# Decode attention: page gathers released after five of eight scoring sub-blocks, and a scoring step that waits for that step's page groups

### What is the reference?

```python
def _mla_sample(q_lat, q_rope, c_kv_new, k_r_new, cache_ckv, cache_kr, layer, page_table, w_uv):
    ...
    def one_seq(args):
        pt, ql, qr, cn, kn = args
        ckv = jnp.concatenate([cache_ckv[layer, pt].reshape(past, KV_LORA), cn], axis=0)
        kr = jnp.concatenate([cache_kr[layer, pt].reshape(past, ROPE_DIM), kn], axis=0)
        return _latent_attention(ql[None], qr[None], ckv[None], kr[None], q_pos, k_pos)[0]

def _latent_attention(q_lat, q_rope, ckv, kr, q_pos, k_pos):
    scores = (jnp.einsum("bqhc,btc->bhqt", q_lat, ckv)
              + jnp.einsum("bqhr,btr->bhqt", q_rope, kr)).astype(jnp.float32) * MLA_SCALE
    mask = k_pos[None, :] <= q_pos[:, None]
    scores = jnp.where(mask, scores, NEG_INF)
    p = jax.nn.softmax(scores, axis=-1).astype(ckv.dtype)
    return jnp.einsum("bhqt,btc->bqhc", p, ckv)
```

### Which lines change?

A new semaphore counts steps of which five of the eight sub-blocks have been scored, and GpSimd waits for it in place of `scored`. At the start of a scoring TensorE also waits until the page groups n+4 to n+7, those gathered in the step before, have landed.

```diff
+        mostly_scored = sem("mostly_scored")
...
                     pe.wait_ge(keys_done, n // 2 + 2)
+                    for y in range(max(n + S, NAT), min(n + 2 * S, NG)):
+                        pe.wait_ge(raw_in[y % NAT], 16 * (y // NAT + 1))
                 for d in part:
                     for f in range(2):
                         for i in range(4):
                             rows = slice(32 * i, 32 * (i + 1))
-                            pe.matmul(cols(i, f), q_rows[rows, b % 2, d, :],
+                            last = pe.matmul(cols(i, f), q_rows[rows, b % 2, d, :],
                                              kT[rows, x:x + S, 2 * f:2 * f + 2, d, :], start=(d == 0), stop=False,
                                              tile_position=(32 * i, f * R))
+                    if d == NB - 4:
+                        last.then_inc(mostly_scored, 1)
...
             for n in range(-S, NG, S):
                 for x in range(n + G, n + G + S):
                     if NAT <= x < NG:
-                        pool.wait_ge(scored, n // S + 1)
+                        pool.wait_ge(mostly_scored, n // S + 1)
                         pool.wait_ge(pv_done, x - NAT + 1)
                         gather_pages(nc, a, e, x)
```

### What did one profiled run look like?

One profiled execution on the slowest core, in us unless ns is written; L12 is line 12 of the kernel. 1 busy time (PEld: TensorE's weight loads), 2 busy tenths in 40 slices (PEclk: granted clock), 3 DMA queues, 4 the chain that ended last, 5 costly groups with the idle time before them and its releaser, 6 DMA issues.

```text
span 1449.7 us, 28032 instructions
## 1 busy us (share of the span) xinstructions
PE 1388.7 (96%) x11192; PEld 1215.7 (84%) x11192; DVE 835.2 (58%) x1615; ACT 515.7 (36%) x1102; POOL 244.9 (17%) x193
## 2 busy tenths in 40 slices
PE   7999999999988889898999999999999999999997
PEld 7998977777655555565899999999999999999885
DVE  3384357676667445445575676664444445567745
ACT  4322466665452222224424333443333343113100
POOL 3110046774632334410100000000000000000000
PEclk9999999999999879899999999999999999999999
DMA  6552020002463445649413113133333327452722
GB/s 243 187 164 87 1 88 1 1 1 65 128 235 97 156 139 178 202 143 368 143 44 90 45 45 90 45 90 97 106 99 117 94 93 272 167 197 72 263 87 73
DMA packets 108437, 174.37 MB, mean 120 GB/s; under 512 B 14002, under 2 KB 77298, under 8 KB 107028
## 3 DMA queue, kind: packets, MB, share of 16 engines
q1 hardware_dynamic: 98068, 136.92, 29.0%
q0 software_dynamic: 10240, 35.66, 7.3%
HBM read 138.49 MB, written 34.06 MB: 119 GB/s over the span
## 4 chain that ended last, share of the span: by engine, by line
PE 52%; DVE 0%; issue 0%; ACT 0%; DVEq 0%
PE ps L2462 35%; PE ps L2493 10%; PE ps L2527 6%; PE ps L2513 0%; DVE p_h L2835 0%; DVE p_h L2838 0%; DVE p_stats L2822 0%; DVE p_h L2818 0%; PE ps L2503 0%; DVE p_mv L2829 0%; ACT p_rt L2610 0%; DVE p_rs L2833 0%; DVE p_stats L2827 0%; DVE p_stats L2826 0%; DVE p_ve L2831 0%
## 5 line engine op out<-in xcount | busy, mean ns | idle before, releaser
L2462 PE MATMUL ps<-p_x,p_w 128*128 128x272 f32 x4032 | 506.7, 289 | 1.1 <-PEq L1993 0.7
L2462 PEld LDWEIGHTS ps<-p_x,p_w 128*128 128x128 f32 x4032 | 506.4, 188 | 1.4 <-issue 1.4
L2493 PE MATMUL ps<-p_uh,p_w 128*128 128x352 f32 (+1 forms) x576 | 141.9, 327 | 0.0
L987 POOL TENSOR_SCALAR p_pr<-p_pr,p_rec 128x896 f32<-128x896 f32 (+3 forms) x64 | 109.7, 1724 | 140.7 <-DVE p_rec L951 140.3
L2712 DVE TENSOR_TENSOR p_w<-p_sum,p_w 128x512 fp32r<-128x512 f32 x94 | 64.9, 691 | 117.8 <-ACT p_w L1920 117.7
L1535 PE MATMUL ps<-p_kT,p_q_rows 32*64 32x256 f32 x2048 | 105.6, 456 | 26.2 <-issue 21.5
L1535 PEld LDWEIGHTS ps<-p_kT,p_q_rows 32*64 32x64 f32 x2048 | 64.6, 158 | 61.8 <-issue 56.2
L1920 ACT ACTIVATE p_w<-p_wr 128x512 fp32r<-128x512 f32 x96 | 60.1, 626 | 131.4 <-PE ps L2493 76.0
L2493 PEld LDWEIGHTS ps<-p_uh,p_w 128*128 128x128 f32 x576 | 101.8, 188 | 0.0
L1032 DVE STREAM_TRANSPOSE p_kT<-p_rawc 128x1024 f32<-128x1024 f32 x64 | 77.7, 1233 | 39.0 <-DMA p_rawc<-cache_ckv,p_rows 37.8
L2493 PE MATMUL ps<-p_ul,p_w 128*128 128x352 f32 (+1 forms) x288 | 94.4, 328 | 0.0
(11 more groups left out here) (338 smaller groups left out, 2477.9 us busy)
## 6 DMA issues: line engine op xcount, KB each, us to landing
p_wr<-w_in SPq DMA_DIRECT2D x48, 512.0 KB, 3.6
g_kept<-p_slots SPq DMA_DIRECT2D x48, 272.0 KB, 2.5
p_ring<-g_kept SPq DMA_DIRECT2D x16, 544.0 KB, 4.9
p_x<-x_kept SPq DMA_DIRECT2D x6, 1088.0 KB, 7.7
t_kept<-p_t_raw SPq DMA_DIRECT2D x16, 272.0 KB, 2.4
p_x<-t_kept SPq DMA_DIRECT2D x4, 1088.0 KB, 9.1
p_gy<-g_kept SPq DMA_DIRECT2D x8, 544.0 KB, 5.8
p_xs<-x_prompt SPq DMA_DIRECT2D x8, 512.0 KB, 4.3
```

Of the source, the lines that this page charges most:

```text
L987: nc.gpsimd.tensor_scalar(pr[:, n % PR, 0:w], pr[:, n % PR, 0:w], rec[:, n % PR:n % PR + 1], None, ALU.mult).then_inc(normed, 1)
L2462: last = pe.matmul(ps[:, lo + z, 0:PW], w[:, q % NW, part, t, :], v[:, t, z * PW:(z + 1) * PW], start=(i in STARTS and t == 0 and n == 0), ...
L2493: last = pe.matmul(ps[:, BANK_OF[g % 8], 0:tn], w[:, q % NW, part, t, :], v[:, t0:t0 + tn], start=(t == 0 and z == 0), stop=(t == KH - 1 a ...
```

### How long did it take before?

| | before |
|---|---|
| time, median of three | 1453.04 us |
| profiled execution: its time, its span | 1451.6 us, 1449.7 us |
| TensorE busy | 1388.7 us (96%) |
| decode scoring (L1535) on TensorE: busy, idle before, of that "issue" | 105.6 us, 26.2 us, 21.5 us |
| gathers of latent pages (L1057), GpSimd: busy, idle before | 65.1 us, 132.8 us |
| mean granted TensorE clock | 0.979 |

### Faster or slower?

The edit cost 0.92% of the run time.

The changed kernel took 1466.68 us (median of ten runs, 1458.23 to 1473.95) against 1453.14 us for the kernel before, measured beside it (ten runs, 1447.78 to 1458.43). The ratio is 1.0092, with a 95% interval of 1.0067 to 1.0117: slower by 13.5 us, where 15 us less was forecast.

The account below looks back on a forecast made before the run. The gathers were taken to hold up TensorE: 2.0 us saved by early release, less 1.0 us or less for the wait, net 1.0 to 1.8 us in each of eleven bursts, 11 to 20 us; forecast 1438 us, range 1426 to 1451.

Parts of the forecast that it names:

- the early release: Decode loop: releasing the burst after 80 of 128 scoring matmuls takes 48 matmuls and 16 rotary ones out, 2.0 us.
- what the wait takes away: Start of scoring: the wait costs 32 matmuls slipped in before landing, 1.0 us, less what stalled slices would have cost.
- a stall that the wait would only rename: TensorE before the landing: some 3 us of idle in the wait replaces stalls lying in the same place.
- what ends the loop: Decode loop: scoring ends, gathers go out, gathers land, the rest of scoring runs; next burst 17.0 us after this one.
- scoring without traffic: TensorE in the decode: without traffic, 98 scoring matmuls take 3.03 us, 31 ns each.
- that landing 9.5 us after the first gather: Burst from 528.86 us: last landing put at 538.3 us, 5.5 us after its issue, about 9.5 after the first.
- the way to the other side: Scoring behind the wait: clock drops to 0.50, value products end late; about 1.8 us lost per step, 1457 us; slower 0.12.
- value products that end after the landing: Decode steps: expected to stay ahead of the landing and hidden; ending after it was part of the 1457 us case.
- The rival that the traffic of the early gathers does the harm: Theory B before the experiments: early release moves traffic onto scoring's end and value products; release alone 1455 us or above.

### Why was the prediction wrong?

**Main cause.** TensorE's wait for the last of four landings costs more than the early release of the gathers gives. With the early release alone the kernel took 1421.63 us, 31.0 us less than the kernel before. With the wait alone it took 1485.24 us, 32.6 us more. With both it took 1466.68 us, so on top of the early release the wait costs 45 us. A sum of the two single effects would come out 1.6 us above the kernel before, and the measured difference is 13.5 us.

**The wrong step: what the wait takes away.** The prediction priced the wait at 1.0 us a step, for the 32 scoring matmuls that the kernel before slipped in ahead of the landing, and took the idle of some 3 us in that place for a stall that the wait would only rename. Compared with the kernel that has the early release alone, the wait moved the start of the scoring from 7.75 to 11.19 us behind the first gather, and lengthened what follows by another 0.55 us: 4.0 us a step, four times the price. The stall was read off a schedule in which scoring started 4.0 us after the first gather, in the thick of the traffic. Once the release is early, scoring starts 7.75 us after it of itself: 7.0 and 8.5 us in turn, at 8.5 behind an idle of 1.1 to 1.6 us that VectorE's transposes of the rotary keys ended. The first 64 matmuls took 3.9 us in five of the six steps that started at 7.0 us and 2.2 us in those that started at 8.5, without a gap of more than 0.25 us between them. Behind the wait the same 64 took 3.72 us in the step shown, because the clock was at its lower level. The wait bought nothing in speed.

**The wrong step under it: what ends the loop.** The prediction had the scoring hang on the last landing ("scoring ends, gathers go out, gathers land, the rest of the scoring runs"). No data dependence says so: the groups that are landing are needed one step later. Nor did the kernel before behave so: in each of its eleven bursts the last gap of more than 0.25 us in TensorE's scoring ended at least 1.4 us before the last landing. The row that the prediction took for scoring without traffic, 98 matmuls in 3.03 us from 554.48 us on, began 1.5 us before that burst's last landing at 555.95 us. This is the window over it in the kernel before (busy us and count of TensorE, its weight loads, VectorE, ScalarE and GpSimd, then the granted clock, the DMA share and GB/s):

```profile
554.00:556.00 2.00, 1.52 (x57) 1.51 (x63) 1.84 (x6) 0.00 (x0) 0.00 (x0) 1.00 0.63 234
```

In nine of the eleven bursts the gaps ended 8.6 to 8.7 us after the first gather, about 1.0 us after GpSimd had finished its last gather instruction of the burst. What holds TensorE up in that stretch is not shown; the share of the DMA engines alone it is not, since with the early release matmuls ran without such gaps at a share of 1.00.

With the early release alone the last landing comes 11.1 us after the first gather, and the next scoring starts 3.3 us before it. It was the change's wait that made the landing a limit. The prediction also put that landing 9.5 us after the first gather, from the fall of the DMA share in one step; over ten steps it is 10.8 us in the kernel before and 11.0 us in the changed one.

**Right in direction, too small: the early release.** It was priced at 2.0 us a step from 48 scoring and 16 rotary matmuls. Alone it shortened the step from 16.11 to 12.91 us, 3.2 us. I take the other 1.2 us for the gaps and the clock drops that went with scoring in the thick of the traffic. The granted clock between 440 and 650 us rose from 0.87 to 0.99, the idle marked "issue" ahead of the scoring matmuls fell from 21.5 to 2.5 us, and that ahead of their weight loads from 56.2 to 29.0 us. How much belongs to each was not separated. The prediction also let the whole burst go out early; the last of its four gathers could not, since it waits for a value product behind the scoring. It came 5.4 us after the first where it was 4.0.

**The clock was named as the way to the other side, and was part of it.** The prediction gave 1457 us for a clock that drops behind each idle wait and value products that end after the landing. The second did not happen: TensorE had done them, and stood idle for 1.8 to 5.4 us before each of the eleven scorings. The clock does drop: to 0.50 after an idle of 4.36 us, and 64 matmuls then took 3.72 us, not 1.98. But it dropped about as much in the kernel before: between 440 and 650 us its mean was 0.87 there and 0.88 in the changed kernel. What the wait threw away is the clock that the early release alone would have kept (0.99). With matmuls put into the idle the kernel took 1453.97 us, 12.7 us less than the changed kernel, and its mean clock over the span was 0.994, against 0.977. So of the wait's 45 us some 13 to 16 are the clock, the upper figure an estimate from the 1.42 us by which scoring and what follows it became shorter in a step. The other 29 to 32 us are the late start itself. The Trainium skill, "TensorE: Matmul & The Clock Gate", section "Why this matters for your kernels", warns that idle gaps between bursts of matmuls throw the array back to its lower clock; this trace agrees. The late start is a cost beside it: with the idle filled, the kernel was still 32.3 us slower than the one that does not wait.

**The rival that the traffic of the early gathers does the harm is excluded**, by the 31.0 us that the early release alone gained. A wait for three of the four groups took 1430.26 us: giving up the last landing returns 36.4 of the 45 us. It starts the scoring 2.2 us sooner, and the clock was at its upper level in eight of eleven steps, against one.

### What carries over to other kernels?

A stall seen while transfers run is the price of working there in that schedule, and no proof that waiting for the transfers is cheaper: move the transfers first, and look at where the work then falls. A wait on data that nobody needs yet makes a hidden transfer a part of the loop, so compare from the trace when the last landing comes and when the engine would start without the wait. When a change has two parts, price each alone; here one gave 31 us and the other cost 45.

### What did the runs show of the hardware?

TensorE's semaphore updates come late while gathers are being issued. This is a stretch of the changed kernel's timeline:

```profile
518.90 1.02 POOL L1057 DMA_INDIRECT p_rawc<-cache_ckv,p_rows  x1 [8.21 <-PE ps L1538]
519.02 0.89 PE L1548 MATMUL ps<-p_rT,p_qrope 32*64 32x256 f32 x16
...
523.29 0.42 DVE L1709 CUSTOM_DVE_ANT_0 p_sc<-ps,p_zero 128x256 f32<-128x256 f32 x1 [12.40 <-remote]
523.35 1.08 ACT L1644 ACTIVATE p_pt<-ps 128x512 f32<-128x512 f32 x2 [4.43 <-DMA p_wr<-w_in]
...
524.38 1.00 POOL L1057 DMA_INDIRECT p_rawc<-cache_ckv,p_rows  x1 [1.81 <-issue]
```

The scores are complete at 519.90 us by the modelled end of the last rotary matmul, but `scored` is updated at 523.26, 3.36 us later, and two more of TensorE's semaphores follow within 0.2 us. VectorE and ScalarE start only then, at 523.29 and 523.35. The fourth gather waits for `pv_done`, which came at 523.43, 1.3 us after the modelled end of its value product, and starts 0.95 us later. The Trainium skill, "Perfetto Trace Analysis", section "Tensor Engine Instruction (MATMUL, LD_WEIGHTS)", says that the profiler estimates a matmul's end and that the semaphore update is pushed when PSUM acknowledges the write. That allows for a gap between the two, and no more is known here of why it reaches 3 us. In the kernel with the early release alone the same update came up to 3.3 us late as well, and that kernel was the fastest, so the delay is not what made the change slow. The fourth gather was issued 5.9 us after the first in the changed kernel and 4.0 us in the kernel before, yet the last landing came 11.0 and 10.8 us after the first: a later issue of 1.9 us moved it by hardly anything.
